# Index keys rotated before their scaling, norm weights moved into evictions, relu kept in PSUM, and three key tiles ahead of the gate

**Trace summary.** The page is one execution under the profiler, slowest core; times in us unless marked ns, Lnnn a source line. Parts: engine busy times, 40 slices in busy tenths (PEclk is TensorE's granted clock), DMA queues, the critical chain, the costliest instruction groups (busy, mean ns, idle before and its releaser), DMA issues.

```text
span 230.8 us, 3333 instructions; the slowest of 8 cores (227.0 to 230.8 us)
## 1 busy us (share of the span) xinstructions
PE 201.1 (87%) x1122; PEld 174.7 (76%) x1122; DVE 178.5 (77%) x375; ACT 135.9 (59%) x266; POOL 113.0 (49%) x128
## 2 busy tenths in 40 slices
PE   0697999966499989999999979967999998999990
PEld 0597999955388879988888858855999896788760
DVE  2576999367726999999999999997998977754443
ACT  2588993697157645546445343518667788874332
POOL 2000000379848998995999955303464220099000
PEclk9999999997769999999999999995999999999997
DMA  4997995943503440197651640000073120023002
GB/s 86 277 327 249 223 186 167 243 163 96 166 0 92 140 135 1 57 208 233 181 167 38 190 138 0 4 0 1 0 224 104 44 86 0 3 67 115 3 0 92
DMA packets 13553, 26.00 MB, mean 113 GB/s; under 512 B 2016, under 2 KB 3296, under 8 KB 13536
## 3 DMA queue, kind: packets, MB, share of 16 engines
q1 hardware_dynamic: 13536, 25.79, 39.9%
HBM read 25.26 MB, written 0.52 MB: 112 GB/s over the span
## 4 chain that ended last, share of the span: by engine, by line
DVE 43%; PE 28%; issue 10%; ACT 7%; DMA 5%; POOL 4%; SPq 1%; POOLq 0%; DVEq 0%
DVE hits L1273 17%; PE psum L799 8%; PE psum L806 4%; PE psum L804 4%; PE psum L805 4%; PE psum L992 4%; DVE cand L1298 4%; DVE xacc L1170 3%; DMA xraw<-xt 3%; POOL wlo L418 3%; DVE acc L1297 3%; DVE mag L1294 3%; DVE score L1255 2%; DMA wraw<-wkeys 2%; DVE flo L1157 2%
## 5 line engine op out<-in xcount | busy, mean ns | idle before, releaser
L418 POOL TENSOR_TENSOR wlo<-wraw,whi 128x512 fp32r<-128x512 f32 x56 | 76.8, 1401 | 22.1 <-ACT whi L534 21.7
L804 PE MATMUL psum<-whi,uhi 128*128 128x512 f32 (+1 forms) x128 | 51.6, 403 | 4.0 <-ACT ka L610 4.0
L805 PE MATMUL psum<-wlo,uhi 128*128 128x512 f32 (+1 forms) x128 | 50.2, 392 | 0.0
L806 PE MATMUL psum<-whi,ulo 128*128 128x512 f32 (+1 forms) x128 | 50.1, 391 | 0.0
L534 ACT ACTIVATE whi<-wraw 128x512 fp32r<-128x512 f32 (+1 forms) x64 | 37.3, 617 | 14.8 <-DMA wraw<-wrest 9.3
L1273 DVE TENSOR_SCALAR_CACHE_REDUCE hits<-score,cand 128x1024 uint8<-128x1024 f32 x31 | 39.4, 1270 | 0.0
L804 PEld LDWEIGHTS psum<-whi,uhi 128*128 128x128 f32 x128 | 25.1, 196 | 8.6 <-ACT ka L610 4.4
L806 PEld LDWEIGHTS psum<-whi,ulo 128*128 128x128 f32 x128 | 24.9, 195 | 4.4
L805 PEld LDWEIGHTS psum<-wlo,uhi 128*128 128x128 f32 x128 | 25.2, 197 | 3.9
L425 POOL TENSOR_TENSOR rs<-ms,neg_half 128x9 f32<-128x9 f32 x1 | 1.8, 1826 | 42.1 <-DVE ms L1193 42.1
L1115 DVE TENSOR_TENSOR plo<-psum,phi 128x512 fp32r<-128x512 f32 x16 | 10.9, 691 | 9.2 <-PE psum L806 7.4
(11 more groups left out here) (234 smaller groups left out, 485.9 us busy)
## 6 DMA issues: line engine op xcount, KB each, us to landing
wraw<-wrest SPq DMA_DIRECT2D x56, 256.0 KB, 3.5
xraw<-xt SPq DMA_DIRECT2D x7, 512.0 KB, 7.7
fraw<-wfirst SPq DMA_DIRECT2D x8, 258.0 KB, 6.1
wraw<-wkeys SPq DMA_DIRECT2D x8, 224.0 KB, 7.0
xraw<-xt SPq DMA_DIRECT2D x2, 256.0 KB, 5.1
caus<-caus SPq DMA_DIRECT2D x1, 512.0 KB, 9.0
h<-xrows SPq DMA_DIRECT2D x1, 512.0 KB, 5.3
fgain<-fgain SPq DMA_DIRECT2D x1, 512.0 KB, 5.1
```

Source lines behind the costliest of these rows:

```text
L418: g.tensor_tensor(split_of(c, 1)[:, k, 0:CHUNK_W[c]], raw, hi, ALU.subtract).then_inc(s_wlo, 1)
L804: te.matmul(dst, xh, wh, start=first, stop=False, **kw)
L805: te.matmul(dst, xh, wl, start=False, stop=False, **kw)
L806: return te.matmul(dst, xl, wh, start=False, stop=last, **kw)
```

**Old kernel.**

- median of 3 runs: 233.38 us (231.62 to 237.07)
- the profiled execution: 232.87 us
- its span on the slowest core (core 0): 230.8 us
- spans of the 8 cores: 227.0 to 230.8 us
- busy: TensorE, VectorE: 201.1 us (87%), 178.5 us (77%)
- busy: ScalarE, GpSimd: 135.9 us (59%), 113.0 us (49%)

**Task.**

```python
u = rmsnorm(h, norm_in_gain[layer])
qa, ka, va, za, qb, ckv, zb, iq, ik, iw = split_columns(u @ w_in[layer])
ckv = rmsnorm(ckv, kv_norm_gain[layer])
kb = apply_rope(ckv @ w_uk[layer], cos, sin)
iq = apply_rope(iq.reshape(B, S, IDX_HEADS, IDX_DIM), cos_h, sin_h)
ik = apply_rope(rmsnorm(ik, idx_k_norm_gain[layer]), cos, sin)
index_score = jnp.einsum('bqhs,bqh->bqs', jax.nn.relu(sc_idx), iwb)
_, sel = lax.top_k(index_score, topk)
```

**Patch.**

- Key chunks 6 and 7 load into two free slots of fraw (`s_wk`), and the mean is made after four of the eight low parts of K.
- The index keys are rotated unscaled, with tables cosg and sing that GpSimd multiplies by the gain of the 16 rotated columns; the row scale rs_i comes with the doubling (one operation); the gain of the other columns is a column ikcol (1.0 in the rotated rows) by which ScalarE and VectorE scale when they split the turned keys.
- The own index queries are evicted first, rotated before the keys, and turned inside key tile 1.
- UNITS: key tile 2 ahead of ZA, key tile 4 ahead of ZB. The index keys are turned inside key tile 2, and so are four scores made; two more inside ZA.
- ScalarE's relu writes back into its bank, and VectorE's sum reads it there; TensorE reuses a bank when the sum is done.
- ScalarE squares the latent after the last relu and scales it by rs_i in eight operations; GpSimd makes the mean. Its gain comes in where ckvT and olat are evicted (kvcol).
- GpSimd waits for the index keys before its roundings of ZA. The first table that ScalarE loads is that of Silu; the compiled program has no load before the sines and none before za. DUTY_AT moves.

Its core (`...` marks what is left out):

```diff
-UNITS = [("F", 0), ("K", 0), ("K", 1), ("ZA", 0), ("K", 2), ("K", 3), ("ZB", 0), ("K", 4), ("K", 5),
+UNITS = [("F", 0), ("K", 0), ("K", 1), ("K", 2), ("ZA", 0), ("K", 3), ("K", 4), ("ZB", 0), ("K", 5),
...
-USES = [(("ik", 0), "V"), (("ik", 1), "V"), (("iq",), "V"), (("ckv", 0), "A"), (("ckv", 1), "A"),
+USES = [(("iq",), "V"), (("ik", 0), "V"), (("ik", 1), "V"), (("ckv", 0), "A"), (("ckv", 1), "A"),
...
-CKV_N = (0, 3)
-DUTY_AT = {16: [("kbT", 0), ("kbT", 1)], 22: [("qa",)]}
+DUTY_AT = {14: [("kbT", 0), ("kbT", 1)], 25: [("qa",)]}
...
-        relu = at("relu", [P, 3, 512], F32, UT + 10 * K)
...
+            if NRAW <= n < STEPS:
+
+                return c, k, fraw[:, n - NRAW, 0:CHUNK_W[c]], s_wk[n - NRAW], 16
+            slot, turn = (n, 0) if n < NRAW else ((n - STEPS) % NRAW, (n - STEPS) // NRAW + 1)
+            return c, k, wraw[:, slot, 0:CHUNK_W[c]], s_w[slot], 16 * (turn + 1)
...
+                if NRAW <= n < STEPS:
+                    sp.wait_ge(s_flo, n - NRAW + NX + 1)
+                elif STEPS <= n < STEPS + NRAW:
+                    sp.wait_ge(s_klo, n - STEPS + 1)
...
+            sp.dma_start(ikrow[:, :], g_ik_in[:, 0:ROT].to_broadcast([P, ROT])).then_inc(s_gi, 16)
+            for rows in (slice(ROT, HD), slice(HD + ROT, P)):
+                sp.dma_start(ikcol[rows, :], g_ik_in[:, ROT:HD].rearrange("o d -> d o")).then_inc(s_gi, 16)
+            sp.dma_start(kvcol[:, :], g_kv_in.rearrange("o d -> d o")).then_inc(s_gi, 16)
...
+            pool.wait_ge(s_sin, 4)
+            pool.wait_ge(s_gi, 64)
+            for dst, src in ((cosg, cosd), (sing, sind)):
+                g.tensor_tensor(dst[:, :, :], src[:, 0:T].rearrange("p t a b -> p t (a b)"),
+                                ikrow[:, :].unsqueeze(1).to_broadcast([P, T, ROT]), ALU.mult).then_inc(s_gain, 1)
 
             pool.wait_ge(s_sq, KT)
             pool.wait_ge(s_xlo, 2 * KT)
             pool.wait_ge(s_flo, KT)
+            pool.wait_ge(s_klo, KT)
             g.memset(va[:, :, WIDTH:WIDTH + HD], 0.0).then_inc(s_padv, 1)
-            lows(C_ZA, 0, 3)
             pool.wait_ge(s_mi, 1)
             rstd(rs_i[:, 0:T], ms_i[:, 0:T]).then_inc(s_ri, 1)
-            lows(C_ZA, 3)
+            pool.wait_ge(s_ikr, 1)
+            lows(C_ZA)
+            rope_key(0)
+            pool.wait_ge(s_csq, T)
+            g.tensor_scalar(ms_i[:, T:2 * T], ms_i[:, T:2 * T], 1.0 / LAT, EPS, ALU.mult, ALU.add).then_inc(s_mi, 1)
             pool.wait_ge(s_mi, 2)
             rstd(rs_i[:, T:2 * T], ms_i[:, T:2 * T]).then_inc(s_ri, 1)
-            rope_key(0)
             rope_key(1)
...
-            highs(C_ZA, 0, 4)
+            a.activation(own_i[:, :], psum[:, B_OWN_I, 0:IH * HD + IH], ACT.Copy, scale=rs[:, T:T + 1])\
+                .then_inc(s_fea, 1)
...
-            act.wait_ge(s_fed, T // 2)
-            act.wait_ge(s_fea, T // 2 + 1)
-            for t in range(T):
-                a.activation(junk[:, 0:LAT], proji[:, t, HD:HD + LAT], ACT.Square,
-                             accum_out=ms_i[:, T + t:T + t + 1]).then_inc(s_csq, 1)
-                if t < T - 1:
-                    act.wait_ge(s_csq, t + 1)
-            a.activation(ka[:, :, 0:HD], proji[:, 0:TA, HD + LAT:KEYW], ACT.Copy).then_inc(s_ka0, 1)
...
             def relu_step(n):
                 act.wait_ge(s_isc, n + 1)
-                if n >= 3:
-                    act.wait_ge(s_isum, n - 2)
                 src = psum[:, 2 * (n // 2 % 2) + n % 2, :]
-                a.activation(relu[:, n % 3, :], src, ACT.Relu).then_inc(s_rel, 1)
-
+                a.activation(src, src, ACT.Relu).then_inc(s_rel, 1)
...
+            highs(C_ZA, 0, 1)
             evac("K", 0)
+            highs(C_ZA, 1, 4)
+            part_high(("iq",), (iqst[0:HD, :], tbank(("iq",), slice(0, HD))))
             evac("K", 1)
+            highs(C_ZA, 4, 5)
+            act.wait_ge(s_gi, 64)
+            act.wait_ge(s_one, 2)
+            for n in range(2):
+                part_high(("ik", n), *natural(ikhi, ("ik", n), n), scales=(ikcol[:, 0:1],) * (n + 1))
+            highs(C_ZA, 5)
             for n in range(2 * IH):
                 relu_step(n)
                 if n == 3:
                     evac("K", 2)
+                    a.activation(ka[:, :, 0:HD], proji[:, 0:TA, HD + LAT:KEYW], ACT.Copy).then_inc(s_ka0, 1)
+            act.wait_ge(s_fed, T // 2)
+            for t in range(T):
+                a.activation(ckvsq[:, t, :], proji[:, t, HD:HD + LAT], ACT.Square,
+                             accum_out=ms_i[:, T + t:T + t + 1]).then_inc(s_csq, 1)
+            evac("ZA", 0)
+            highs(C_ZB, 0, 4)
             evac("K", 3)
+            act.wait_ge(s_ri, 2)
+            for t in range(T):
+                v = proji[:, t, HD:HD + LAT]
+                a.activation(v, v, ACT.Copy, scale=rs_i[:, T + t:T + t + 1]).then_inc(s_ckvn, 1)
+            highs(C_ZB, 4)
+            act.wait_ge(s_ckvn, T)
+            a.activation(chi[:, :, :], proji[:, :, HD:HD + LAT], ACT.Copy).then_inc(s_chi, 1)
+            evac("K", 4)
             for n in range(2):
+                bank_copy(("ckv", n), ckvT[:, n * 512:(n + 1) * 512], tbank(("ckv", n)), scale=kvcol[:, 0:1])
             evac("ZB", 0)
             for n in range(2):
                 bank_copy(("kb", n), kb[:, 4 * n:4 * n + 4, :, :].rearrange("p t e d -> p (t e d)"), tbank(("kb", n)))
+            highs(C_V, 0, 6)
...
-                    pe.wait_ge(s_rel, n - 3)
+                    pe.wait_ge(s_isum, n - 3)
...
+            def idx_query():
+                pe.wait_ge(s_iqr, 1)
+                turn(("iq",), [own_i[:, j * HD:(j + 1) * HD] for j in range(IH)])
+
             unit("K", 0)
-            unit("K", 1)
-            unit("ZA", 0, idx_keys)
-            pe.wait_ge(s_iqr, 1)
-            turn(("iq",), [own_i[:, j * HD:(j + 1) * HD] for j in range(IH)])
-            unit("K", 2, lambda: [idx_scores(n) for n in range(4)])
-            for n in range(4, 2 * IH):
+            unit("K", 1, {6: idx_query})
+            unit("K", 2, {1: idx_keys, 5: lambda: [idx_scores(n) for n in range(4)]})
+            for n in range(4, 6):
                 idx_scores(n)
+            unit("ZA", 0, {2: lambda: [idx_scores(n) for n in range(6, 2 * IH)]})
             unit("K", 3)
-            pe.wait_ge(s_ckvn, 2)
+            unit("K", 4)
+            pe.wait_ge(s_ckvn, T)
...
+            def ik_low(name, n):
+                dve.wait_ge(s_hi, rounded(name))
+                b, g = tbank(name), ikcol[:, 0:1]
+                if n == 0:
+                    parts = [(slice(NEAR, SEQ), b)]
+                else:
+                    parts = [(slice(1, NEAR, 2), b[:, 0:256]), (slice(0, NEAR, 2), b[:, 256:512])]
+                for cols, src in parts:
+                    ins = v.scalar_tensor_tensor(iklo[:, cols], src, g, ikhi[:, cols].bitcast(F32),
+                                                 ALU.mult, ALU.subtract)
+                ins.then_inc(s_fv, 1)
...
-            for k in range(KT):
+            for k in range(KT // 2):
-
+            for k in range(KT // 2, KT):
+                k_low(k)
...
-            dve.wait_ge(s_ri, 1)
-            dve.wait_ge(s_gi, 32)
-            ik = proji[:, :, 0:HD]
-            step(v.tensor_tensor(ik, ik, rs_i[:, 0:T].unsqueeze(2).to_broadcast([P, T, HD]), ALU.mult))
-            step(v.tensor_tensor(ik, ik, g_ik[:, :].unsqueeze(1).to_broadcast([P, T, HD]), ALU.mult))
...
-            step(rope(ik, flat(cosd, slice(0, T)), flat(sind, slice(0, T)), [P, T, ROT],
-                      dropeA[:, 0:T, :], dropeB[:, 0:T, :]))
-            v.tensor_copy(ikdup[:, :, :, :], ik.unsqueeze(2).to_broadcast([P, T, 2, HD])).then_inc(s_ikr, 1)
-            dve.wait_ge(s_csq, T)
-            v.tensor_scalar(ms_i[:, T:2 * T], ms_i[:, T:2 * T], 1.0 / LAT, EPS, ALU.mult, ALU.add).then_inc(s_mi, 1)
-            dve.wait_ge(s_fea, T // 2 + 1)
+            dve.wait_ge(s_gain, 2)
+            ik = proji[:, :, 0:HD]
+            step(rope(ik, cosg[:, :, :], sing[:, :, :], [P, T, ROT], dropeA[:, 0:T, :], dropeB[:, 0:T, :]))
+            dve.wait_ge(s_ri, 1)
+            both = [P, T, 2, HD]
+            v.tensor_tensor(ikdup[:, :, :, :], ik.unsqueeze(2).to_broadcast(both),
+                            rs_i[:, 0:T].unsqueeze(2).unsqueeze(3).to_broadcast(both), ALU.mult).then_inc(s_ikr, 1)
+            part_low(("iq",), (iqst[HD:P, :], tbank(("iq",), slice(0, HD)), iqst[0:HD, :]))
+            dve.wait_ge(s_gi, 64)
+            dve.wait_ge(s_one, 2)
-                natural_low(("ik", n), n, ikhi, iklo)
-            part_low(("iq",), (iqst[HD:P, :], tbank(("iq",), slice(0, HD)), iqst[0:HD, :]))
+                ik_low(("ik", n), n)
...
-                v.scalar_tensor_tensor(score[:, cols], relu[:, n % 3, :], iw[:, head:head + 1],
+                v.scalar_tensor_tensor(score[:, cols], psum[:, 2 * (n // 2 % 2) + n % 2, :], iw[:, head:head + 1],
-                ckv = proji[:, :, HD:HD + LAT]
-                if n == CKV_N[0]:
```

(10 more changed lines are left out.)

70 lines of the change are left out of this document (28 added, 42 removed).

**Forecast.** TensorE's work and waits were taken as the bound, with VectorE's chain the other side: 232.87 us less 18.6 (11.5 + 0.8 + 5.0 + 1.3) plus 4.7 gives 219.0 us. Own range 217 to 222, with rivals 215 to 226.

**Outcome.** Run time went down by 4.5%.

The changed kernel took 222.03 us (median of four, 221.65 to 222.46), the kernel before beside it 232.52: a ratio of 0.955, 95% interval 0.951 to 0.960. Forecast were 219.0 us within 215 to 226. In some executions, whatever the kernel, the cores of one die are granted a lower clock and the time is longer; ratios are taken from the others. The profiled execution took 222.46 us, with a span of 220.7.

What follows compares the result with a forecast made beforehand.

Steps and rivals of the forecast that it cites:

- Long waits and their clock: TensorE in ZA and the turn of the index keys: both long waits and their slow clock go, 11.5 us.
- latent: TensorE's wait for the latent goes, 0.8 us: ScalarE's eight scalings end at 72.6, TensorE turns it at 74.9.
- Relu in PSUM: VectorE's score sums reading PSUM take about 0.74 us, not held by GpSimd; eight end at about 62.5, before 86.65.
- rival C: PSUM sums still blocked at 1.78 us each, search starts 8 us later and ends at 139: 222 us; chance 4%.
- The search: VectorE's threshold search: same 67 us, ends at about 131, ahead of TensorE's first scores at 135.4.
- Waits for qalo, mask and kraw: TensorE's three waits go because the search ends before the first scores: 1.5 + 1.8 + 1.7 = 5.0 us.
- New stalls: TensorE waits for GpSimd's late chain: V0 2.7 us, QA 1.4, QA's rotation 0.6; 4.7 us in all.
- QA's roundings follow at the old distance of 12.6 us, set by ScalarE's: GpSimd after V's roundings: QA's run 99.4 to 109.5, TensorE wants chunk 7 at 108.1, a loss of 1.4 us.
- Other cores had less slow clock but the same waits, so they end near the same place: At the sum: the 219.0 us worked out from the profiled execution was taken to hold near enough for other cores.
- A: GpSimd is not late: latent squares at 0.31 us, QA's loads sooner, V0 and QA on time; 214 to 216 us; 12%.
- B: More stalls in the new order, ScalarE's relus and latent scalings late, passing to V0: 222 to 227 us; chance 17%.
- D: TensorE, kept short by GpSimd from V0 to QA, granted 1.2 GHz there and through V1: 233 us, no faster; 4%.

Runs made afterwards that it cites:

- the repetition: The changed kernel measured once more without any edit, to stand beside the variants on the same chip: 220.68 us, ratio 0.948 to the kernel before.
- both edits: Changed kernel with latent's low part on VectorE, two V roundings ahead of the keys' rotation, and uv and strip loads ahead of V's last two: 216.71 us, ratio 0.935.

**Why the prediction was right, and where it missed.**

*Long waits and their clock* (11.5 us), *latent* (0.8). Right. From the last sum to the turn of kb it was 60.92 us and is 48.69, 12.2 us less against 12.3. The reason was given too widely. Of the mean ahead of the last roundings, the rotation of unscaled keys and the order of the units, none alone is needed (0.954, 0.948 and 0.955 without it); with the keys scaled first and GpSimd's roundings beside VectorE 6.1 us come back. How the rest of the 12.2 us divides among the parts no run shows. The step "then one scaled copy, 1.2 us" was exact (1.23).

*Relu in PSUM.* The sums take 0.74 us and the roundings 1.26, as forecast, and rival C is out. That it saved nothing wasn't said: undone, it costs 2.3 us of a search that is early.

*The search.* Right that its 20 us are not a gain. The slack was sized too small, about 4 us from its end to the first scores: TensorE wants the mask only for its third scores, and ten us more cost 1.7 on core 0 and nothing in the time.

*Waits for qalo, mask and kraw* (5.0 us), *slow clock* (1.3). All three are gone. From the turn of kb to that of qb core 0 gained 1.95 us (57.29 to 55.34), where the sum has 5.0 less 4.7; from there to the last matmul 1.57.

*New stalls.* V0 lost 3.6 us for 2.7: against the sums, GpSimd started 0.6 us later and TensorE 0.3 us earlier than forecast. QA and the turn of qa were to lose 1.4 and 0.6 us; on core 0 they lost under 0.1 (from the end of V0 to that turn 16.75 us, 16.70 before). Here is the step that failed: "QA's roundings follow at the old distance of 12.6 us, set by ScalarE's". GpSimd's 2.53 us of idle time ahead of QA were ScalarE waiting for loads behind uv and strip. They differ by core and by execution (before: 2.53 on core 0, 0.71 on core 3; after: 0.76 and 2.25), so they are no distance to be carried over from one core.

*The other cores.* "Other cores had less slow clock but the same waits, so they end near the same place" is the sentence that makes the 3 us between 219.0 and 222.0. Core 0 ended at 216.4 for 216.9, and that nearness is in part luck: it started 1.2 us late and lost 0.9 us more in V0, but lost 1.9 us less at QA and about 0.8 us less behind it. The slowest core ended at 220.7. In the repetition moving 640 KB of loads took 2.6 us off the time. In the first measurement the clock had a share too: cores 2 and 3 were late by their loads, the slowest, core 7, by its clock. Of that share the runs show only the 1.4 us between the medians.

*Rivals.* A gave 214 to 216 us if GpSimd isn't late: with both edits the loads are in time and V0 still loses 2.0 us, and the kernel takes 216.7. B's time (222 to 227) came true at its lower end, but hardly by its hand-overs: relus and latent scalings were over by 63.3 and 74.7, where the forecast has 61.7 and 72.6, of which 1.2 us is the late start, and what reached V's roundings is the 0.6 us above. D's shape was seen, a clock below 1 between V0 and the scores, but at 0.81 with TensorE busy, not behind its waits for GpSimd: while V0 is stretched core 0 is granted 1.00. The Trainium skill ("TensorE: Matmul & The Clock Gate", A second HAM failure mode: psum-queue depth-cycling) tells of a kernel in which such short idles made the clock swing; in V0's gaps on core 0 (90 to 100: busy 8.27, granted clock 1.00) the trace does not show it.

**What to carry to other kernels.**

An engine that is late by a constant on one core can be late by a load on another: ask of every idle time that goes into a sum whether a DMA ended it, and compare it over the cores first. When a change brings work forward, look through the load queue for what was harmless there; large loads that are wanted late belong into a stretch where the queues are idle. And before an intricate rewrite that shortens a chain of small operations, see whether another engine's traffic is what makes them long.

**What was not expected of the hardware.**

In the first measurement TensorE's granted clock fell to 0.81, neither of the two levels of 1.2 and 2.4 GHz, while it was busy 10.00 us of 10; the repetition of the same kernel had a mean of 0.99 or more on every core. The Trainium skill ("TensorE: Matmul & The Clock Gate", Seeing it yourself) tells of a third level, 13/16 of the full clock, to which a peak-current limit takes a whole die once three of its cores run dense matmuls. The trace agrees in the level and in that the cores it strikes are busy; it differs in that cores 4 and 5 were granted 1.00 from 65 to 75 while 6 and 7 had 0.81.

And a rotation product of 128 columns, 0.29 us alone, took 1.23 to 1.34 us beside GpSimd's roundings, four times as long, where a scaling of 512 columns went from 0.69 to 1.70 and a sum with one PSUM input did not change. By the Trainium skill ("SBUF — State Buffer", Who interferes with whom) a VectorE instruction with two SBUF inputs contends with a GpSimd instruction that reads SBUF, as the second input comes through an interface that the two share. The trace agrees: each of these operations took 0.9 to 1.1 us longer, a little less than one rounding alone (1.26 us).
